# Forget-gate attention: values kept whole, even and odd key blocks weighed in the two column halves in fp32

## The chip, the cores and the metric

The kernel runs on one core of a Trainium2 chip. The metric is the device time of one execution in microseconds (us): the median of three runs, lower is better. Engines are named as in the profile: PE is the matmul engine, PEld its weight loads, DVE the vector engine, ACT the scalar engine, POOL and SP the other two (SP issues the DMAs).

## The reference, cut to what matters

Three blocks are chained over a sequence of 2048 rows of 1024. The change lies in the second block's forgetting attention, 8 heads of width 64:

```
q = rmsnorm(heads(...), q_g);  k = rmsnorm(heads(...), k_g);  v = heads(...)
c = cumsum(log_sigmoid(fl + b_f))                   # per head
s = einsum('bhqd,bhkd->bhqk', q, k) * 64**-0.5 + c[q] - c[k]
s = where(key <= query, s, -inf)
o = einsum('bhqk,bhkd->bhqd', softmax(s), v)        # all of it in fp32
```

## The kernel before, in words

The program is a sequence of stages, each with its own buffers. In a stage every engine has an instruction stream of its own, written out by hand or as a loop, and streams wait for one another only by semaphores. Two stages are touched.

**fox_project (tiles named fp_).** It runs over 16 tiles of 128 rows and computes q, k, v, the forget logits and the gate from split weights: fp32 data is held as a high part of type fp32r and a low part, the rest of it, and the products high by high, high by low and low by high are summed. For v, ACT copies half of a tile's values from PSUM to `vt` as the high part (L2178, L2188, which signal `v_high`), DVE subtracts it from PSUM for the low part (`low_of_v`, L2222, which signals `taken[2]` or `taken[3]`), and SP stores 128 x 1024 numbers, high and low interleaved per head (L2093). In the last tile DVE's stream has, after the first low part, the forget logits, the squares and scaling of q and k, and then the second low part; after the loop comes the cumulative sum of the logits.

**forgetting_attention (tiles named fa_).** Queries are taken in pairs of tiles j = 0 to 7 (256 queries; tile p = 0, 1 of the pair), and 8 heads in each: 64 pairs (j, head), numbered n. A pair has j + 1 "beats" of two key blocks each (k = 0 to j), 288 beats in all. PE's stream is fixed by `walk`, which merges three kinds of work:

- `score(n, p, c)`: scores of 128 queries by up to 512 keys into one of four PSUM banks (`sc`): one bf16 product that adds the forget term (L2500), at the diagonal a causal one (L2502), and two fp32r ones for the high and the low part of q (L2503, L2504). DVE takes the bank to `sm` with a running maximum (L2663, `topped`) and forms the negative top (L2666); ACT exponentiates in place (L2584, `p_ready`). Scores run 3 banks ahead of the beat that uses them.
- `turn(at)`: four 128x128 transposes of a beat (three at the diagonal) from `sm` into one of two PSUM banks `tp` (L2518). It first waits for `p_split` of the beat two before, which frees the bank. ACT copies `tp` to `pT.high` (L2611, `p_high`), then DVE subtracts it from `tp` for `pT.low` (L201, `p_split`).
- `weigh(at - 2)`: with stationary [v high, v low] of one key block and head, 128 columns, and P high (L2533) and P low (L2534) moving, so that PSUM rows 0 to 63 sum the products with v high and rows 64 to 127 those with v low. A beat off the diagonal has four such fp32r matmuls of 256 columns. A diagonal beat (k = j, "edge") has two of 256 and two of 128 columns, and for j = 0 a beat has six of 128.

At the end of a pair ACT copies `ov` to `oT` (L2619). At the end of each j, `turn_back` multiplies `oT` by `fold`, which transposes it back and adds the two halves of rows (L2560), and DVE divides and gates (L2688, L2690). Values are loaded two tiles at a time, 512 KB a tile (L2448).

Of the kernel before, what the change touches and what calls it, by code (L numbers as in the profile page):

```python
# [98 lines left out]
def heads(ap, n):  # L99

    return ap.rearrange("p (h d) -> p h d", h=n)
# [1918 lines left out]
def fox_project(nc, kept, w_in, q_g, k_g, b_f, masks, keys, values, cum3, queries, gates, raw=()):  # L2020


    with ExitStack() as ctx:
# [13 lines left out]
        gate2 = [sb(f"gate2{p}", [P, FX]) for p in range(2)]  # L2037
        vt = [sb(f"vt{p}", [P, FX_HEADS, 2, FX_DIM], F32R) for p in range(2)]
        sq = sb("sq", [P, 2 * FX])
# [17 lines left out]
        ms_ready, rms_ready, qk_ready, turned, qT_ready, kT_ready = (sem(n) for n in ("ms_ready", "rms_ready", "qk_ready", "turned", "qT_ready", "kT_ready"))  # L2057
        v_high = sem("v_high")
        stored, gate_stored, k_stored, v_stored = ([sem(f"{n}{p}") for p in range(2)] for n in ("stored", "gate_stored", "k_stored", "v_stored"))
# [7 lines left out]
        def _(sp):  # L2067
# [10 lines left out]
            def step(i, hi, pi, t, ht, pt):  # L2078
                if i is not None:
                    if not (isinstance(i, int) and i == TILES - 1):  # L2080
                        later = bass.ds((i + 1) * P if isinstance(i, int) else sp.snap((i + 1) * P), P)
                        need(sp, chunk_ready, 5 * i)
                        front.load(sp, later, 1 - pi)
                if t is not None:
                    rows = rows_of(sp, t)
                    sp.wait_ge(qT_ready, t + 1)
                    sp.dma_start(queries[rows, :], qT[pt][:]).then_inc(stored[pt], 16)
                    sp.wait_ge(kT_ready, 2 * t + 2)
                    sp.dma_start(keys[rows, :], kT[pt][:].rearrange("p h k -> p (h k)").bitcast(F32)).then_inc(k_stored[pt], 16)
                if i is not None:  # L2090
                    rows = rows_of(sp, i)
                    sp.wait_ge(taken[3], i + 1)
                    sp.dma_start(values[rows, :], vt[pi][:].rearrange("p h n d -> p (h n d)").bitcast(F32)).then_inc(v_stored[pi], 16)  # L2093
                    sp.wait_ge(taken[4], i + 1)
                    sp.dma_start(gates[rows, :], gate2[pi][:]).then_inc(gate_stored[pi], 16)
# [59 lines left out]
        def _(act):  # L2155
            act.wait_ge(set_up, 1)

            def step(i, hi, pi, t, ht, pt):
# [13 lines left out]
                if i is not None:  # L2172
# [4 lines left out]
                    act.copy(forget[:, bass.ds(i, 1), :], pj[2][:, HALF_V:HALF_V + FX_HEADS].unsqueeze(1))  # L2177
                    act.copy(vt[pi][:, 0:4, 0, :], heads(pj[2][:, 0:HALF_V], 4)).then_inc(v_high, 1)  # L2178
                    if isinstance(i, int) and i == TILES - 1:
# [7 lines left out]
                    act.wait_ge(chunk_ready, 5 * i + 4)  # L2187
                    act.copy(vt[pi][:, 4:8, 0, :], heads(pj[0][:, 0:HALF_V], 4)).then_inc(v_high, 1)  # L2188
                    act.wait_ge(chunk_ready, 5 * i + 5)
# [25 lines left out]
        def _(dve):  # L2215
            dve.wait_ge(set_up, 1)
            H = 2 * FX_HEADS

            def low_of_v(i, pi, n):
                dve.wait_ge(v_high, 2 * i + n + 1)  # L2220
                half = vt[pi][:, 4 * n:4 * n + 4]
                dve.tensor_tensor(half[:, :, 1], heads(pj[2 - 2 * n][:, 0:HALF_V], 4), half[:, :, 0].bitcast(F32), ALU.subtract).then_inc(taken[2 + n], 1)  # L2222

# [30 lines left out]
            def step(i, hi, pi, t, ht, pt):  # L2254
# [22 lines left out]
                if i is not None:  # L2277
                    need(dve, v_stored[pi], 16 * hi)
                    low_of_v(i, pi, 0)
                    if isinstance(i, int) and i == TILES - 1:  # L2280
                        forgets()
                        dve.wait_ge(taken[1], TILES)
                        squares(i, pi)
                        dve.wait_ge(ln_ready, 1)
                        dve.tensor_tensor(forget[:], fa[:], fe[:], ALU.add).then_inc(soft_ready, 1)
                        scale(i, pi)
                    low_of_v(i, pi, 1)
                    need(dve, gate_stored[pi], 16 * hi)
                    dve.wait_ge(tanh_ready, i + 1)
                    dve.scalar_tensor_tensor(gate2[pi][:], tanh[:], 1.0, pj[1][:], ALU.add, ALU.mult).then_inc(taken[4], 1)  # L2290
# [35 lines left out]
def forgetting_attention(nc, masks, keys_dram, values_dram, cum3, queries, gates, mixed):  # L2326
    with ExitStack() as ctx:
# [7 lines left out]
        keysT = sb("keysT", [P, FX_HEADS, SEQ], F32R)  # L2335
        values = sb("values", [P, TILES, FX_HEADS, 2 * FX_DIM], F32R)

# [7 lines left out]
        rden = sb("rden", [P, FX_HEADS])  # L2345
        pT = [Parts(s, f"pT{n}", [P, BANK]) for n in range(3)]
        oT = sb("oT", [P, FX_HEADS, 2 * P])
# [6 lines left out]
        q_here, q_high, q_ready, here, stored = ([sem(f"{n}{p}") for p in range(2)] for n in ("q_here", "q_high", "q_ready", "here", "stored"))  # L2354
        (scored, topped, neg_ready, p_ready, p_turned, p_high, p_split, weighed, ov_taken, o_ready) = (sem(n) for n in (
            "scored", "topped", "neg_ready", "p_ready", "p_turned", "p_high", "p_split", "weighed", "ov_taken", "o_ready"))
        k_here, v_here = ([sem(f"{n}{g}") for g in range(TWOS)] for n in ("k_here", "v_here"))
# [72 lines left out]
        def _(sp):  # L2430
# [15 lines left out]
            def load_values(j):  # L2446
                for t in (2 * j, 2 * j + 1):
                    sp.dma_start(values[:, t].rearrange("p h d -> p (h d)").bitcast(F32), values_dram[t * P:(t + 1) * P, :]).then_inc(v_here[j], 16)  # L2448

# [35 lines left out]
        def _(pe):  # L2485
# [20 lines left out]
            def turn(at):  # L2506
                n, k = beats[at]
                if k * 2 * P % EXP_COLS == 0:
                    pe.wait_ge(p_ready, soft_of[n, 1, k * 2 * P // EXP_COLS] + 1)
                need(pe, p_split, at - 1)  # L2510
                edge = k == n // FX_HEADS
# [9 lines left out]
            def weigh(at):  # L2521

                n, k = beats[at]
                j, h = divmod(n, FX_HEADS)
                if k == 0:
                    need(pe, ov_taken, n - 1)
                    if h == 0:
                        pe.wait_ge(v_here[j], 32)
                pe.wait_ge(p_split, at + 1)
                edge = k == j  # L2530
                parts, out = pT[at % 3], ov[n % 2]
                def both(m, src, dst, start, stop):
                    pe.matmul(out[:, dst], values[:, 2 * k + m, h, :], parts.high[:, src], start=start, stop=False)  # L2533
                    return pe.matmul(out[:, dst], values[:, 2 * k + m, h, :], parts.low[:, src], start=False, stop=stop)  # L2534

                if j == 0:
                    both(0, slice(0, P), slice(0, P), True, True)
                    both(0, slice(P, 2 * P), slice(P, 2 * P), True, False)
                    one = both(1, slice(2 * P, 3 * P), slice(P, 2 * P), False, True)
                elif edge:  # L2540
                    both(1, slice(2 * P, 3 * P), slice(P, 2 * P), False, False)
                    one = both(0, slice(0, 2 * P), slice(0, 2 * P), False, True)
                else:
                    both(0, slice(0, 2 * P), slice(0, 2 * P), k == 0, False)
                    one = both(1, slice(2 * P, 4 * P), slice(0, 2 * P), False, False)
                one.then_inc(weighed, 1)
# [19 lines left out]
        def _(act):  # L2566
# [38 lines left out]
            def beat(at):  # L2605
                if at < len(beats):
# [3 lines left out]
                    cols = (3 if k == n // FX_HEADS else 4) * P  # L2610
                    act.copy(pT[at % 3].high[:, 0:cols], tp[at % 2][:, 0:cols]).then_inc(p_high, 1)  # L2611
                if 0 <= at - 3 < len(beats):
# [14 lines left out]
        def _(dve):  # L2627
            dve.wait_ge(consts_in, 16 * CONSTS)
            dve.tensor_copy(ident16[:], ident[:])
            dve.tensor_tensor(fold[:], ident[:, 0:FX_DIM], ident[:, FX_DIM:P], ALU.add)  # L2630
            dve.tensor_copy(causal[:], sm[:, 0:P])
            dve.tensor_copy(pick[:].rearrange("p a b -> p (a b)"), sm[:, SEQ:SEQ + FX_HEADS * P]).then_inc(set_up, 1)
            dve.drain()
# [33 lines left out]

            def beat(at):
                at -= 1
                if 0 <= at < len(beats):  # L2670
                    n, k = beats[at]
                    dve.wait_ge(p_high, at + 1)
                    cols = (3 if k == n // FX_HEADS else 4) * P
                    pT[at % 3].take_low(dve, lambda ap: ap[:, 0:cols], tp[at % 2][:, 0:cols]).then_inc(p_split, 1)

            def finish(j, p):
# [15 lines left out]
            for half in range(2):  # L2692
                for p in range(2):
                    low_of_q(0, half, p)
            walk(top, beat, finish)

# [902 lines left out]
def build_program(nc, a, c, out):  # L3599
# [20 lines left out]
    rwkv_project(nc, x1, a["norm_g_2"], a["w_in_2"][0], RW_COLS + 3 * FX + FX_HEADS, par, c, packed, bonuses, totals, kept)  # L3620
    keys, values = scratch("keys_dram", [SEQ, FX_HEADS * P]), scratch("values_dram", [SEQ, 2 * FX])
    with ExitStack() as ctx:
# [62 lines left out]
```

## Time and profile before

| | |
|---|---|
| median of 3 runs | 4354.03 us (4351.99 to 4356.62) |
| the profiled execution, its own time | 4356.29 us |
| its span, first to last instruction | 4354.5 us |
| mean granted PE clock | 0.964 |
| forgetting_attention, first score to last weighing | 2567 to 3126 us of the span |
| fox_project | ends at about 2555 us |

A row of instructions grouped by line gives line, engine, operation, output <- inputs, tile of the array or shape, and the number; then busy time and the mean ns of one; then the idle time of the engine just before them with what ended it. A matmul's first input is the moving one. Durations of matmuls include their latency, so that neighbours overlap; the distance from start to start is what one costs in a stream. A plain fp32 matmul shows as two records, an fp32r or bf16 one as one. A few per cent of the matmul records are missing.

### The profile page before, as it was taken

The numbers are of one execution on the slowest core, as the hardware profiler recorded it, in microseconds if no ns is written. First come the engines' busy times: TensorE is split into PE (matmuls) and PEld (weight loads), VectorE is DVE, ScalarE is ACT, GpSimd is POOL, SyncE is SP. The second block draws the span as 40 slices with busy tenths as digits, with TensorE's granted clock in tenths as the row PEclk, the third lists the DMA queues.
The fourth block names the chain that finished last, engine by engine and source line by source line (L and its number), as shares of the span: only waits on it lengthen the run. The fifth ranks groups of instructions, "written<-read, shape, count | busy, mean of one in ns | idle before, by whom it ended". The sixth has DMA issues, their size and how long they took to land. (4 is left out here: it accounts for less than half of the span.)

```text
span 4354.5 us, 72180 instructions
## 1 busy us (share of the span) xinstructions
PE 4005.3 (92%) x27073; PEld 3353.5 (77%) x27130; DVE 2451.6 (56%) x5025; ACT 1477.3 (34%) x3249; POOL 500.1 (11%) x509
## 2 busy tenths in 40 slices
PE   8999799999799988999799978999898998999889
PEld 7888678887577767999788867778786776777677
DVE  5444545554566765777543347777634443777733
ACT  4333322222322223555411136666512111323221
POOL 0000012222000001222211100000000110122200
PEclk9999999999899998999799989999999999999989
DMA  4111411221534432122323244010235224332243
GB/s 154 51 67 63 148 57 65 71 71 54 197 123 135 144 108 84 58 65 70 122 104 113 113 146 134 20 40 11 74 130 180 107 103 152 112 104 92 92 140 119
DMA packets 218620, 434.76 MB, mean 100 GB/s; under 512 B 36803, under 2 KB 90692, under 8 KB 218278
## 3 DMA queue, kind: packets, MB, share of 16 engines
q1 hardware_dynamic: 218406, 431.89, 29.0%
q8 instruction: 136, 2.23, 0.2%
q14 instruction: 78, 0.64, 0.0%
HBM read 248.20 MB, written 146.93 MB: 91 GB/s over the span
## 5 line engine op out<-in xcount | busy, mean ns | idle before, releaser
L265 PE MATMUL rp_pj<-rp_w_high,rp_hT_high 128*128 128x512 f32 (+1 forms) x640 | 235.6, 377 | 24.0 <-DVE rp_gate L1458 17.5
L2663 DVE TENSOR_SCALAR_CACHE_REDUCE fa_sm<-fa_sc 128x512 f32<-128x512 f32 (+2 forms) x320 | 194.3, 609 | 92.8 <-PE fa_sc L2504 82.1
L265 PE MATMUL fp_pj<-fp_w_high,fp_hT_high 128*128 128x512 f32 (+2 forms) x640 | 216.9, 353 | 23.3 <-DMA fp_hT_low<-kept_low_dram 19.9
L266 PE MATMUL rp_pj<-rp_w_low,rp_hT_high 128*128 128x512 f32 (+1 forms) x640 | 230.4, 369 | 0.0
L266 PE MATMUL fp_pj<-fp_ahead_w_low,fp_hT_high 128*128 128x512 f32 (+2 forms) x640 | 214.6, 350 | 0.0
L265 PE MATMUL hg_pj<-hg_w_high,hg_hT_high 128*128 128x512 f32 x512 | 208.3, 407 | 5.7 <-DVE hg_w_low L255 5.7
L2611 ACT CAST fa_pT_high<-fa_tp 128x512 fp32r<-128x512 f32 (+1 forms) x288 | 161.1, 560 | 148.5 <-PE fa_tp L2518 146.3
L265 PE MATMUL rc_pj<-rc_w_high,rc_hT_high 128*128 128x512 f32 (+1 forms) x512 | 190.2, 379 | 17.0 <-DMA rc_ident<-const_ident 9.7
L2518 PE MATMUL fa_tp<-fa_ident,fa_sm 128*128 128x128 f32 x1088 | 176.1, 283 | 31.2 <-DVE fa_pT_low L201 14.5
L266 PE MATMUL hg_pj<-hg_w_low,hg_hT_high 128*128 128x512 f32 x512 | 201.2, 393 | 0.0
L201 DVE TENSOR_TENSOR fa_pT_low<-fa_tp,fa_pT_high 128x512 fp32r<-128x512 f32 (+1 forms) x288 | 188.9, 656 | 14.1 <-ACT fa_pT_high L2611 14.1
L2518 PEld LDWEIGHTS fa_tp<-fa_ident,fa_sm 128*128 128x128 f32 x1088 | 125.5, 142 | 91.7 <-DVE fa_pT_low L201 38.7
L2584 ACT ACTIVATE fa_sm<-fa_sm,fa_negtop 128x1024 f32<-128x1024 f32 (+4 forms) x192 | 173.7, 905 | 23.8 <-DVE fa_spare L2666 22.7
L2533 PE MATMUL fa_ov<-fa_pT_high,fa_values 128*128 128x256 f32 (+1 forms) x584 | 177.7, 326 | 0.1
L265 PEld LDWEIGHTS rp_pj<-rp_w_high,rp_hT_high 128*128 128x128 f32 x640 | 121.4, 190 | 61.3 <-ACT rp_hT_high L176 20.6
L265 PE MATMUL sw_pj<-sw_w_high,sw_hT_high 128*128 128x256 f32 (+1 forms) x512 | 151.6, 324 | 16.6 <-DMA sw_ident<-const_ident 14.0
L2503 PE MATMUL fa_sc<-fa_keysT,fa_qT_high 128*128 128x512 f32 (+2 forms) x320 | 164.1, 513 | 0.0
L265 PE MATMUL sh_pj<-sh_w_high,sh_hT_high 128*128 128x512 f32 x384 | 154.5, 402 | 6.7 <-ACT sh_hT_high L176 3.7
L2534 PE MATMUL fa_ov<-fa_pT_low,fa_values 128*128 128x256 f32 (+1 forms) x584 | 156.3, 284 | 0.0
L265 PEld LDWEIGHTS fp_pj<-fp_w_high,fp_hT_high 128*128 128x128 f32 x640 | 122.1, 191 | 39.4 <-DMA fp_hT_low<-kept_low_dram 20.1
L266 PE MATMUL sh_pj<-sh_ahead_w_low,sh_hT_high 128*128 128x512 f32 x384 | 150.8, 393 | 0.0
L269 PE MATMUL rp_pj<-rp_w_high,rp_hT_low 128*128 128x512 f32 (+1 forms) x640 | 143.4, 366 | 0.0
(586 smaller groups left out, 10538.2 us busy)
## 6 DMA issues: line engine op xcount, KB each, us to landing
rw_given<-rw_packed_dram SPq DMA_DIRECT2D x48, 512.0 KB, 3.7
rc_back<-rc_XB SPq DMA_DIRECT2D x48, 336.0 KB
rw_packed_dram<-rp_M SPq DMA_DIRECT2D x48, 256.0 KB, 2.6
rp_M<-rp_U SPq DMA_DIRECT2D x16, 728.0 KB, 4.7
hg_xt<-in_x SPq DMA_DIRECT2D x16, 512.0 KB, 3.6
kept_x_high_dram<-hg_hT_high SPq DMA_DIRECT2D x16, 512.0 KB, 3.4
kept_x_low_dram<-hg_hT_low SPq DMA_DIRECT2D x16, 512.0 KB, 4.2
sw_hT_high<-kept_x_high_dram SPq DMA_DIRECT2D x16, 512.0 KB, 3.6
```

What stands on the lines that cost most here:

```text
L201: return dve.tensor_tensor(part(self.low), whole, part(self.high).bitcast(F32), ALU.subtract)
L265: pe.matmul(out, hT.high[:, kc, :], high[:, kc, lo:hi], start=kc == 0, stop=False)
L266: pe.matmul(out, hT.high[:, kc, :], low[:, kc, lo:hi], start=False, stop=False)
L269: last = pe.matmul(out, hT.low[:, kc, :], high[:, kc, lo:hi], start=False, stop=kc == KC - 1)
L2503: pe.matmul(bank, qT[p].high[:, h, :], keysT[:, h, keys], start=False, stop=False)
L2518: one = pe.transpose(tp[at % 2][:, to:to + P], sm[:, block_at:block_at + P], ident[:])
L2533: pe.matmul(out[:, dst], values[:, 2 * k + m, h, :], parts.high[:, src], start=start, stop=False)
L2534: return pe.matmul(out[:, dst], values[:, 2 * k + m, h, :], parts.low[:, src], start=False, stop=stop)
L2584: act.activation(view, view, ACT.Exp, bias=negtop[:, unit(n, p) % 16:unit(n, p) % 16 + 1], accum_out=total[j % 2][p][:, i, h:h + 1]).then_ ...
L2611: act.copy(pT[at % 3].high[:, 0:cols], tp[at % 2][:, 0:cols]).then_inc(p_high, 1)
L2663: dve.tensor_scalar(sm[:, to:to + cols], bank_of(slot)[:, 0:cols], 0.0, NEG, ALU.add, ALU.max, accum_out=tops[:, four, c:c + 1]).then_inc( ...
```

## The change

`vt`, `values` and the scratch tensor in memory hold v whole in fp32, half as wide. `low_of_v` and `v_high` go; ACT's copies signal `taken[2]` and `taken[3]` themselves, SP waits for both. In the attention `pT` is one fp32 tile: ACT's copy signals `p_taken`, DVE's subtraction is gone, and DVE's `beat` is empty. `weigh` has one fp32 product per key block, with v of 64 columns stationary: the even block's goes to PSUM rows 0 to 63 and the odd one's to rows 64 to 127. `fold` is as before and now adds the even and the odd sum. For j = 0 a product with a tile of zeros (new, set once by DVE) fills the part that has no odd block.

```diff
@@ fox_project @@
-        vt = [sb(f"vt{p}", [P, FX_HEADS, 2, FX_DIM], F32R) for p in range(2)]
+        vt = [sb(f"vt{p}", [P, FX_HEADS, FX_DIM]) for p in range(2)]
+                    sp.wait_ge(taken[2], i + 1)
                     sp.wait_ge(taken[3], i + 1)
-                    act.copy(vt[pi][:, 0:4, 0, :], heads(pj[2][:, 0:HALF_V], 4)).then_inc(v_high, 1)
+                    act.copy(vt[pi][:, 0:4, :], heads(pj[2][:, 0:HALF_V], 4)).then_inc(taken[2], 1)
-                    act.copy(vt[pi][:, 4:8, 0, :], heads(pj[0][:, 0:HALF_V], 4)).then_inc(v_high, 1)
+                    act.copy(vt[pi][:, 4:8, :], heads(pj[0][:, 0:HALF_V], 4)).then_inc(taken[3], 1)
-                    need(dve, v_stored[pi], 16 * hi)
-                    low_of_v(i, pi, 0)
                     if isinstance(i, int) and i == TILES - 1:
+                        dve.wait_ge(taken[2], TILES)
                         forgets()
...
-                    low_of_v(i, pi, 1)
@@ forgetting_attention @@
-        values = sb("values", [P, TILES, FX_HEADS, 2 * FX_DIM], F32R)
+        values = sb("values", [P, TILES, FX_HEADS, FX_DIM])
+        zeros = sb("zeros", [P, P])
-        pT = [Parts(s, f"pT{n}", [P, BANK]) for n in range(3)]
+        pT = [sb(f"pT{n}", [P, BANK]) for n in range(3)]
@@ turn @@
-                need(pe, p_split, at - 1)
+                need(pe, p_taken, at - 1)
@@ weigh @@
-                pe.wait_ge(p_split, at + 1)
-                edge = k == j
-                parts, out = pT[at % 3], ov[n % 2]
-                def both(m, src, dst, start, stop):
-                    pe.matmul(out[:, dst], values[:, 2 * k + m, h, :], parts.high[:, src], start=start, stop=False)
-                    return pe.matmul(out[:, dst], values[:, 2 * k + m, h, :], parts.low[:, src], start=False, stop=stop)
+                pe.wait_ge(p_taken, at + 1)
+                edge, moving = k == j, pT[at % 3]
+                def product(m, src, dst, start, stop, what=moving):
+                    part = slice(m * FX_DIM, (m + 1) * FX_DIM)
+                    return pe.matmul(ov[n % 2][part, dst], values[:, 2 * k + m, h, :], what[:, src], start=start, stop=stop)
                 if j == 0:
-                    both(0, slice(0, P), slice(0, P), True, True)
-                    both(0, slice(P, 2 * P), slice(P, 2 * P), True, False)
-                    one = both(1, slice(2 * P, 3 * P), slice(P, 2 * P), False, True)
-                elif edge:
-                    both(1, slice(2 * P, 3 * P), slice(P, 2 * P), False, False)
-                    one = both(0, slice(0, 2 * P), slice(0, 2 * P), False, True)
+                    product(1, slice(0, P), slice(0, P), True, True, zeros)
+                product(0, slice(0, 2 * P), slice(0, 2 * P), k == 0, edge)
+                if edge:
+                    one = product(1, slice(2 * P, 3 * P), slice(P, 2 * P), k == 0, True)
                 else:
-                    both(0, slice(0, 2 * P), slice(0, 2 * P), k == 0, False)
-                    one = both(1, slice(2 * P, 4 * P), slice(0, 2 * P), False, False)
+                    one = product(1, slice(2 * P, 4 * P), slice(0, 2 * P), k == 0, False)
                 one.then_inc(weighed, 1)
@@ ACT @@
-                    act.copy(pT[at % 3].high[:, 0:cols], tp[at % 2][:, 0:cols]).then_inc(p_high, 1)
+                    act.copy(pT[at % 3][:, 0:cols], tp[at % 2][:, 0:cols]).then_inc(p_taken, 1)
@@ DVE @@
-            def beat(at):
-                at -= 1
-                if 0 <= at < len(beats):
-                    n, k = beats[at]
-                    dve.wait_ge(p_high, at + 1)
-                    cols = (3 if k == n // FX_HEADS else 4) * P
-                    pT[at % 3].take_low(dve, lambda ap: ap[:, 0:cols], tp[at % 2][:, 0:cols]).then_inc(p_split, 1)
-            walk(top, beat, finish)
+            walk(top, lambda at: None, finish)
```

## Rows read from the trace of the kernel before

**Rows 1.** The page's first part: each engine's busy time, share, instructions.

```profile
PE 4005.3 (92%) x27073; PEld 3353.5 (77%) x27130; DVE 2451.6 (56%) x5025; ACT 1477.3 (34%) x3249; POOL 500.1 (11%) x509
```

**Rows 2.** Windows of the attention: stretch, length, busy time by engine, clock, DMA.

```profile
2567.00:2630.00 63.00, 46.65 (x281) 40.82 (x285) 34.00 (x147) 32.00 (x94) 0.00 (x0) 0.73 0.76 219
2630.00:3127.00 497.00, 477.62 (x3233) 392.34 (x3287) 385.72 (x1118) 331.17 (x674) 0.00 (x0) 1.00 0.12 36
```

**Rows 3.** Waits, 2630 to 3127: waiter, releaser, total us, times, longest.

```profile
PEld fa_tp L2518 <- DVE fa_pT_low L201: 37.5, 96, 2.1
PEld fa_tp L2518 <- issue: 24.5, 50, 1.4
ACT fa_sm L2584 <- DVE fa_spare L2666: 15.6, 23, 1.8
```

**Rows 4.** Timeline of PE, one beat of j = 7: start, us, what.

```profile
3064.45 0.39 PE L2504 MATMUL fa_sc<-fa_keysT,fa_qT_low 128*128 128x512 f32 x1
3064.68 0.60 PE L2518 MATMUL fa_tp<-fa_ident,fa_sm 128*128 128x128 f32 x4
3065.04 0.36 PE L2533 MATMUL fa_ov<-fa_pT_high,fa_values 128*128 128x256 f32 x1
...
3065.61 0.39 PE L2500 MATMUL fa_sc<-cum,fa_pick 128*128 128x512 bf16 x1
...
3066.07 0.40 PE L2504 MATMUL fa_sc<-fa_keysT,fa_qT_low 128*128 128x512 f32 x1
3066.41 0.63 PE L2518 MATMUL fa_tp<-fa_ident,fa_sm 128*128 128x128 f32 x4
3066.80 0.37 PE L2533 MATMUL fa_ov<-fa_pT_high,fa_values 128*128 128x256 f32 x1
```

**Rows 5.** Timeline of PE's weight loads around the same beat.

```profile
3064.48 0.56 PEld L2518 LDWEIGHTS fa_tp<-fa_ident,fa_sm 128*128 128x128 f32 x4
```

**Rows 6.** Timeline of ACT: ends of two heads of j = 7.

```profile
3064.20 0.38 ACT L2619 COPY fa_oT<-fa_ov 128x256 f32<-128x256 f32 x1
3078.00 0.38 ACT L2619 COPY fa_oT<-fa_ov 128x256 f32<-128x256 f32 x1
```

**Rows 7.** Instructions by line and shape, 2565 to 3140: DVE's subtraction, ACT's copy.

```profile
L201 DVE TENSOR_TENSOR fa_pT_low<-fa_tp,fa_pT_high 128x512 fp32r<-128x512 f32 x224 | 153.5, 686 | 12.8 <-ACT fa_pT_high L2611 12.8
L2611 ACT CAST fa_pT_high<-fa_tp 128x512 fp32r<-128x512 f32 x224 | 130.8, 585 | 134.7 <-PE fa_tp L2518 132.9
```

**Rows 8.** Timeline of PE in the first block's window attention, fp32 of 64 columns.

```profile
1085.88 0.40 PE L848 MATMUL sw_sc<-sw_wo_high,sw_mixT_low 128*128 128x512 f32 x1
1086.21 1.95 PE L880 MATMUL sw_ov<-sw_pT,sw_vr 128*64 128x256 f32 x16
1088.09 0.50 PE L846 MATMUL sw_sc<-sw_wo_high,sw_mixT_high 128*128 128x512 f32 x1
```

**Rows 9.** Timeline of PE in the third block, a pair in two column halves.

```profile
3823.80 0.65 PE L3323 MATMUL rc_b<-rc_S,rc_qT 128*64 128x256 f32 x4
3824.29 0.61 PE L3327 MATMUL rc_b<-rc_S,rc_CT 128*64 128x128 f32 x8
```

**Rows 10.** Timeline of PE in the first block: 64 columns, then full width.

```profile
501.65 1.09 PE L481 MATMUL hg_rest_o<-hg_S,hg_qdT 128*64 128x128 f32 x16 [1.30 <-DVE hg_S L611]
502.68 1.16 PE L484 MATMUL hg_rest_o<-hg_v,hg_A 128*128 128x128 f32 x8
```

**Rows 11.** Timeline of PE in the third block: one column half twice running.

```profile
3677.84 0.45 PE L2999 MATMUL sh_pooled<-sh_window,sh_PU 128*64 128x128 f32 x4 [0.46 <-ACT sh_PU L3054]
...
3678.54 0.44 PE L3000 MATMUL sh_pooled<-sh_window_prev,sh_pu_prev 128*64 128x128 f32 x4
```

**Rows 12.** Timeline of fox_project's last tile, DVE.

```profile
2533.30 0.42 DVE L2222 TENSOR_TENSOR fp_vt<-fp_pj,fp_vt 128x256 fp32r<-128x256 f32 x1 [1.05 <-ACT fp_vt L2178]
2533.82 0.29 DVE L2246 TENSOR_TENSOR fp_forget<-fp_forget,fp_bias 128x128 f32<-128x128 f32 x1
```

**Rows 13.** DMA issues, 2550 to 3140: count, KB each, us to landing.

```profile
fa_values<-values_dram SPq DMA_DIRECT2D x16, 512.0 KB, 6.8
```

More of the change, by code:

```diff
@@ L2057, in fox_project @@
         ms_ready, rms_ready, qk_ready, turned, qT_ready, kT_ready = (sem(n) for n in ("ms_ready", "rms_ready", "qk_ready", "turned", "qT_ready", "kT_ready"))
-        v_high = sem("v_high")
         stored, gate_stored, k_stored, v_stored = ([sem(f"{n}{p}") for p in range(2)] for n in ("stored", "gate_stored", "k_stored", "v_stored"))
@@ L2091, in step @@
                     rows = rows_of(sp, i)
+                    sp.wait_ge(taken[2], i + 1)
                     sp.wait_ge(taken[3], i + 1)
-                    sp.dma_start(values[rows, :], vt[pi][:].rearrange("p h n d -> p (h n d)").bitcast(F32)).then_inc(v_stored[pi], 16)
+                    sp.dma_start(values[rows, :], vt[pi][:].rearrange("p h d -> p (h d)")).then_inc(v_stored[pi], 16)
                     sp.wait_ge(taken[4], i + 1)
@@ L2217, in _ @@
             H = 2 * FX_HEADS
[L2219 to L2222, printed above, removed]
             def squares(t, pt):
@@ L2354, in forgetting_attention @@
         q_here, q_high, q_ready, here, stored = ([sem(f"{n}{p}") for p in range(2)] for n in ("q_here", "q_high", "q_ready", "here", "stored"))
-        (scored, topped, neg_ready, p_ready, p_turned, p_high, p_split, weighed, ov_taken, o_ready) = (sem(n) for n in (
-            "scored", "topped", "neg_ready", "p_ready", "p_turned", "p_high", "p_split", "weighed", "ov_taken", "o_ready"))
+        (scored, topped, neg_ready, p_ready, p_turned, p_taken, weighed, ov_taken, o_ready) = (sem(n) for n in (
+            "scored", "topped", "neg_ready", "p_ready", "p_turned", "p_taken", "weighed", "ov_taken", "o_ready"))
         k_here, v_here = ([sem(f"{n}{g}") for g in range(TWOS)] for n in ("k_here", "v_here"))
@@ L2447, in load_values @@
                 for t in (2 * j, 2 * j + 1):
-                    sp.dma_start(values[:, t].rearrange("p h d -> p (h d)").bitcast(F32), values_dram[t * P:(t + 1) * P, :]).then_inc(v_here[j], 16)
+                    sp.dma_start(values[:, t].rearrange("p h d -> p (h d)"), values_dram[t * P:(t + 1) * P, :]).then_inc(v_here[j], 16)
             load_q(0, 0)
@@ L2631, in _ @@
             dve.tensor_copy(causal[:], sm[:, 0:P])
+            dve.memset(zeros[:], 0.0)
             dve.tensor_copy(pick[:].rearrange("p a b -> p (a b)"), sm[:, SEQ:SEQ + FX_HEADS * P]).then_inc(set_up, 1)
@@ L3620, in build_program @@
     rwkv_project(nc, x1, a["norm_g_2"], a["w_in_2"][0], RW_COLS + 3 * FX + FX_HEADS, par, c, packed, bonuses, totals, kept)
-    keys, values = scratch("keys_dram", [SEQ, FX_HEADS * P]), scratch("values_dram", [SEQ, 2 * FX])
+    keys, values = scratch("keys_dram", [SEQ, FX_HEADS * P]), scratch("values_dram", [SEQ, FX])
     with ExitStack() as ctx:
```

## The prediction

> **What bounds the kernel now.** The page's engine line comes first: PE is busy 92% of the span, DVE 56% [rows 1]. Then the windows of the attention. From 2630 to 3127 PE is busy 477.6 of 497 us at full granted clock, DVE 386, ACT 331; before that, 2567 to 2630, PE has 46.7 of 63 at a mean clock of 0.73, while the first loads come in [rows 2]. So the attention goes by PE's stream. PE's busy time counts latencies twice over, so the waits are read next: the weight loads of `turn`'s transposes wait 37.5 us in all for DVE's subtraction, 96 times, and 24.5 us for "issue", 50 times [rows 3]. Last, the timeline of one beat gives the prices, from start to start. There [rows 4] the transposes take 3064.68 to 3065.04, the four weighing products up to 3065.61, the scores up to 3066.07, and a score's last product is followed by transposes after 0.23 without a wait (3064.45 to 3064.68) and after 0.34 with one (3066.07 to 3066.41). A beat without a wait is therefore 3066.07 + 0.23 - 3064.68 = 1.62 us.
>
> **Part 1: DVE's subtraction goes (288 times, 189 us with the 64 short ones).** A 128x512 one takes 0.686 us [rows 7]. DVE isn't the bound, so this is worth only what PE waits for it. Two readings. (a) Waits: 37.5 + 24.5 = 62.0 us over 146 waits; without a wait the first weight load runs 0.20 ahead of the first transpose [rows 4, 5], so 146 x 0.20 = 29 us of it is no loss, 33 is. A beat that has waited also loses the load's lead: transposes to weighing take 0.39 in place of 0.36 [rows 4], 146 x 0.03 = 4. Sum 37. (b) Heads: two heads of j = 7 end 13.80 us apart [rows 6]; 8 beats of 1.62 are 12.96, so 0.84 is waiting, 0.105 a beat, 30 us over 288 beats. Stretch (a) begins at 2630, so some 3 us for the beats before it come on top: 30 to 40 in all. I take 36, nearer to (a), since (b) knows one group of heads only. What is late next on `turn` is ACT's copy (0.585 us [rows 7]), which ends before the subtraction starts; with ACT busy 331 of 497 us it is done a beat earlier than needed. I count all 36 as saved.
>
> **Part 2: the products.** Before, from weighing's first record to the next operation 0.57 us (3065.04 to 3065.61), and weighing's first record comes 0.03 after the last transpose starts (four transposes in 0.36, one each 0.107), so last transpose to next operation is 0.60. After, a beat has two plain fp32 products of 128 rows by 64 columns. The trace has this form three times:
> - window attention, eight of 256 columns in alternating column halves: from 1086.21 to the next operation at 1088.09, 1.88 us; with 0.213 each (16 records at 0.107), 1.71, the rest is 0.17, of which 0.05 is the first weight load and 0.12 a pause before the full-width form returns [rows 8];
> - a pair of exactly the new shape: 3823.80 to 3824.29, 0.49 = 0.05 + 2 x 0.213 + 0.01 [rows 9];
> - eight of 128 columns, 501.65 to 502.68: 1.03 = 0.05 + 8 x 0.107 + 0.12 [rows 10].
>
> So one costs 0.213 per 256 columns, no more than two fp32r records, and changing from 64 columns to full width costs 0.12. The way in: L848 streams 512 columns, 0.213 from 1085.88, and the 64-column form starts at 1086.21, 0.12 after that [rows 8].
>
> A regular beat after: last transpose 0.05, pause 0.12, load 0.05, products 2 x 0.213 = 0.43, pause 0.12: 0.77 against 0.60, +0.17. There are 280 beats from j = 1, 56 of them at the diagonal: 224 x 0.17 = 38.1. A diagonal beat has 256 and 128 columns: 0.05 + 0.12 + 0.05 + 0.32 + 0.12 = 0.66; before it took, by the same reading as the regular one (its four fp32r records are bound by the weight loads, not by the columns), 0.58: 56 x 0.08 = 4.5. For j = 0, 0.77 against six records of about 0.11 plus the 0.03, some 0.70: 8 x 0.07, under 1. Cost: 43 us. Bounds of the two pauses together: 0 (pauses that hide behind the short transposes, which no row shows) and 0.34 (all of the 0.17 of [rows 8, 10] is pause, both ways); over 288 beats that is -69 to +29 on this term. I take 0.24, since [rows 8, 10] agree on the way out and [rows 8] has both ways.
>
> One rule of the skill speaks against this. The Trainium skill's "FP8 and Floating Point Precision", section TensorE Precision Notes, says that true fp32 takes four passes through the array. The full-width fp32 row does: its eight records take (1.16 - 0.29) / 7 = 0.124 each, 0.25 for 128 columns [rows 10]. The 64-column rows do not, with 0.107 [rows 8 to 11]. By the rule alone a product of 256 columns would cost 0.43, and the sum would be that of rival 3.
>
> **Part 3: the rest.** In the last tile of fox_project the chain to the end runs over DVE: the first subtraction (0.42) stands ahead of the forget logits, which now wait for ACT's copy alone [rows 12]. That is 0.5 at most; the second one stands beside other work. In the loop PE has no wait for either, and SP's added wait is for a copy that comes a chunk earlier than the one it waited for already. Loads of values halve (512 KB a tile, 6.8 us to landing [rows 13]). Queries that come in beside the first ones may land up to 1 us sooner. The zeros are one short DVE instruction in a stretch in which DVE waits. Together -1.5, bounds -3 and 0.
>
> **Sum.** +43 - 36 - 1.5 = +5.5 us on the profiled execution's 4356.3, which is 2.3 over the median of the runs: 4354 + 5 = 4359. DVE loses 189 us of work and PE gains a little: a large change with a small result. Its own range: 43 +- 9 and 36 +- 5 make 4349 to 4370.
>
> **Rivals.**
> 1. Faster: a pause is not paid in this sequence. The last transpose has 128 columns, and its end may already be past when weighing's weights are asked for. For it: each transposes' weight load and stream already run one after the other here (0.107 each), so there is slack. Against: the way in of [rows 8] stands behind a stream of 512 columns, and the way out of [rows 10] behind one of 128, alike. Without the way in, 224 x 0.05 - 56 x 0.04 = 9 in place of 43: 4354 + 9 - 37.5 = 4326. Without both, 224 x -0.07 - 56 x 0.16 = -25: 4292.
> 2. Slower: PE goes on waiting at `turn`, now for ACT. ACT's stream is in order, an exponential of 1024 columns stands ahead of a copy, and ACT itself waits 15.6 us for DVE's tops [rows 3]. If half of the 36 stays, 4359 + 18 = 4377. It decides where a copy ends later than two beats (3.2 us) after its transposes. Against: DVE, freed, gives the tops sooner, and ACT is idle a third of the stretch.
> 3. Slower by far: the 64-column product costs its full passes. Then each 256 columns cost 0.213 more: 224 x 0.43 + 56 x 0.32 + 8 x 0.43 = 118, 4477. For alternating halves the 1.88 us for eight excludes it [rows 8]. A milder form: the cheap price comes from both halves running at once, so that at the diagonal the 128 columns of one half hide nothing of the other's: 56 x 0.107 = 6, 4365. Against it: one half is used twice running, 16 records in 3678.54 + 0.44 - 3677.84 = 1.14 with latency, still 0.107 for 128 columns [rows 11]. The Trainium skill's "TensorEngine Tiling (Array Packing)", section Key Properties, has different tiles work in parallel, which would be this form.
>
> **Chances.** The sum 0.48, rival 1 0.25, rival 2 0.20, rival 3 0.07 in both forms. A measurement of this kernel tells about 0.2%, 8.7 us, from no change. The sum lies mostly inside (0.34), at times above (0.12), seldom below (0.02). Rival 1 is faster, rivals 2 and 3 nearly all slower. Faster 0.26, same 0.38, slower 0.36. The range reaches to 4338, into rival 1's partial pauses, and to 4380, past rival 2; what is left out is rival 1 in full and rival 3.
>
> **What would show it.** In the timeline of PE: last transpose to weighing's first record 0.17 and not 0.03; two pairs of records 0.26 and 0.22 apart; the next operation 0.77 after the last transpose. No waits of `turn` for DVE, and few for ACT. Heads of j = 7: 13.80 - 0.84 + 7 x 0.17 + 0.08 = 14.2 us. DVE busy 189 us less. It would be wrong if those heads are under 13.7 (pauses hidden), or if `turn`'s waits for ACT's copy sum to over 10 us.

## The result and the profile after

The changed kernel takes 4365.7 us (median of 15 runs, 4357.8 to 4374.8); the kernel before took 4356.3 beside it (15 runs, 4347.3 to 4362.5). The ratio is 1.0024, 95% interval 1.0016 to 1.0031: 7 to 14 us slower, where +5 was forecast. The profiled execution of the changed kernel took 4364.9 (span 4363.0); that of before 4356.3 (span 4354.5). One execution of experiment 8 took 6743 us at a mean granted clock of 0.55 and is left out of its numbers.

The page's engine line, against [rows 1]: DVE gave up 175 us, PE has 24 more.

```profile
PE 4029.5 (92%) x27073; PEld 3267.3 (75%) x27130; DVE 2276.6 (52%) x4706; ACT 1477.8 (34%) x3249; POOL 499.9 (11%) x509
```

The windows of the attention, against [rows 2]; it now ends 9 us later. From 2630 on PE is busy 99% of the time where it was 96%. In the first 63 us DMA has a little less to do and the mean granted clock is 0.83 where it was 0.73.

```profile
2567.00:2630.00 63.00, 47.38 (x310) 33.75 (x314) 28.58 (x140) 34.93 (x103) 0.00 (x0) 0.83 0.73 199
2630.00:3136.00 506.00, 502.66 (x3202) 312.67 (x3254) 229.10 (x838) 328.49 (x665) 0.00 (x0) 1.00 0.10 30
```

The waits from 2630 to 3140 (waiter, releaser, total us, times, longest), against [rows 3]. The 62 us of weight loads of `turn` (now L2512) have shrunk to 3.5 and 2.3. A new row is there: weighing's first weight load waits for nothing that the profile shows, 0.17 us each time, in nearly every beat. That is the pause on the way in. The first weight load of a score (L2494) has new rows too, of which the larger names DVE. That isn't a wait for DVE. The load stands idle for 0.385 us by the median whether the row names DVE or "issue", the scores begin 0.585 after weighing in both cases, and where the row names DVE its read had ended 0.12 before the load began, by the median. It is time in which the products are still streaming, and the pause on the way out.

```profile
DVE fa_sm L2655 <- PE fa_sc L2498: 222.0, 235, 2.0
...
PEld fa_sc L2494 <- DVE fa_sm L2655: 76.8, 200, 0.4
PEld fa_ov L2528 <- issue: 44.9, 267, 0.2
...
PEld fa_sc L2494 <- issue: 23.2, 68, 0.4
ACT fa_sm L2575 <- DVE fa_spare L2658: 15.6, 21, 2.0
...
PEld fa_tp L2512 <- issue: 3.5, 9, 0.4
PEld fa_tp L2512 <- ACT fa_pT L2602: 2.3, 1, 2.3
```

The timeline of PE, one regular beat of j = 7, against [rows 4]. Transposes to weighing take 0.52 (was 0.36), weighing to the scores 0.59 (0.57), and the beat is 3075.48 - 3073.68 = 1.80 (1.62).

```profile
3073.68 0.60 PE L2512 MATMUL fa_tp<-fa_ident,fa_sm 128*128 128x128 f32 x4
3074.20 0.65 PE L2528 MATMUL fa_ov<-fa_pT,fa_values 128*64 128x256 f32 x4
3074.79 0.39 PE L2494 MATMUL fa_sc<-cum,fa_pick 128*128 128x512 bf16 x1
...
3075.48 0.38 PE L2512 MATMUL fa_tp<-fa_ident,fa_sm 128*128 128x128 f32 x2
```

The weight loads around that place, against [rows 5]: the load of weighing no longer runs ahead of its product. Both begin at 3074.20.

```profile
3073.45 0.59 PEld L2512 LDWEIGHTS fa_tp<-fa_ident,fa_sm 128*128 128x128 f32 x4
3074.20 0.20 PEld L2528 LDWEIGHTS fa_ov<-fa_pT,fa_values 128*64 128x64 f32 x4 [0.17 <-issue]
```

ACT's copies of oT, against [rows 6]: two heads of j = 7 end 14.37 apart (13.80 before, 14.2 forecast).

```profile
3072.99 0.38 ACT L2610 COPY fa_oT<-fa_ov 128x256 f32<-128x256 f32 x1
...
3087.36 0.38 ACT L2610 COPY fa_oT<-fa_ov 128x256 f32<-128x256 f32 x1
```

Such copies give a table of where the time goes: from the first score to the start of the last oT copy of each pair of query tiles j, in us, one profiled execution of each kernel. `e1` and `e5` are experiments below: the kernel before without DVE's subtraction, and the changed kernel with it.

| end of j | 0 | 1 | 2 | 3 | 4 | 5 | 6 | 7 |
|---|---|---|---|---|---|---|---|---|
| before | 39.1 | 79.8 | 127.2 | 189.8 | 263.3 | 351.0 | 451.7 | 559.1 |
| after | 33.2 | 74.7 | 124.3 | 185.6 | 262.4 | 352.6 | 458.3 | 568.0 |
| e1 | 38.3 | 77.0 | 122.7 | 177.3 | 246.1 | 326.7 | 421.3 | 520.3 |
| e5 | 34.1 | 76.8 | 127.0 | 193.0 | 271.7 | 365.2 | 473.4 | 586.5 |

After gains 5.9 us in the first pair and loses it again from j = 4 on. The whole attention is 9.0 longer. The span is 8.5 longer: the first score comes 0.7 later, and what follows the attention takes 1.2 less.

### The profile page after: what moved, and what is told of

Its sections match the earlier page's. It is cut to its first block and busy times, and to the rows that moved or that the text cites. A ratio compares the mean times of both kernels' runs of the same rounds, so it can differ in the third digit from the quotient of the medians.

```text
span 4363.0 us, 71861 instructions
## 1 busy us (share of the span) xinstructions
PE 4029.5 (92%) x27073; PEld 3267.3 (75%) x27130; DVE 2276.6 (52%) x4706; ACT 1477.8 (34%) x3249; POOL 499.9 (11%) x509
## 5 line engine op out<-in xcount | busy, mean ns | idle before, releaser
L2602 ACT COPY fa_pT<-fa_tp 128x512 f32<-128x512 f32 (+1 forms) x288 | 160.9, 559 | 160.6 <-PE fa_tp L2512 157.6
L2528 PE MATMUL fa_ov<-fa_pT,fa_values 128*64 128x256 f32 (+1 forms) x1152 | 188.4, 394 | 0.0
L2512 PE MATMUL fa_tp<-fa_ident,fa_sm 128*128 128x128 f32 x1088 | 168.3, 275 | 14.2 <-ACT fa_pT L2602 8.9
L2512 PEld LDWEIGHTS fa_tp<-fa_ident,fa_sm 128*128 128x128 f32 x1088 | 133.8, 141 | 46.7 <-ACT fa_sm L2575 13.3
L266 PEld LDWEIGHTS rp_pj<-rp_w_low,rp_hT_high 128*128 128x128 f32 x640 | 122.5, 191 | 19.4
L266 PEld LDWEIGHTS fp_pj<-fp_ahead_w_low,fp_hT_high 128*128 128x128 f32 x640 | 122.2, 191 | 14.8
```

What stands on the lines that cost most here:

```text
L266: pe.matmul(out, hT.high[:, kc, :], low[:, kc, lo:hi], start=False, stop=False)
L2512: one = pe.transpose(tp[at % 2][:, to:to + P], sm[:, block_at:block_at + P], ident[:])
L2528: return pe.matmul(ov[n % 2][part, dst], values[:, 2 * k + m, h, :], what[:, src], start=start, stop=stop)
L2602: act.copy(pT[at % 3][:, 0:cols], tp[at % 2][:, 0:cols]).then_inc(p_taken, 1)
```

## The experiments

**1. DVE's subtraction alone.** The kernel before without DVE's beat; PE waits for ACT's copy, and P high is streamed twice.

```
-                need(pe, p_split, at - 1)
+                need(pe, p_high, at - 1)
...
-                    return pe.matmul(out[:, dst], values[:, 2 * k + m, h, :], parts.low[:, src], start=False, stop=stop)
+                    return pe.matmul(out[:, dst], values[:, 2 * k + m, h, :], parts.high[:, src], start=False, stop=stop)
...
-            walk(top, beat, finish)
+            walk(top, lambda at: None, finish)
```

> The kernel before with DVE's subtraction for P low left out; PE waits for ACT's copy alone, and P high moves twice in place of P high and P low, so that PE streams as much as before (the output is P high counted twice). It measures what PE's waits for the subtraction are worth. Theory (prediction, part 1): 36 us, bounds 30 to 40: 4356 - 36 = 4320, heads of j = 7 near 13.0 us. Rival (PE goes on waiting at the transposes, now for ACT's copy): half stays, 4338. Rival (the waits cost nothing, PE catches up elsewhere): 4356.

Measured: 4317.0 (4312.8 to 4317.9, 4 runs) against 4356.7, ratio 0.991 (0.9896 to 0.9925): -40 us, 38.8 of it in the attention. The waits from 2630 to 3088 show ACT's copy once:

```profile
PEld fa_tp L2518 <- ACT fa_pT_high L2611: 2.4, 1, 2.4
PEld fa_tp L2518 <- ACT fa_sm L2584: 2.2, 1, 2.2
```

The wait for the subtraction was worth all that the trace of before said, at the top of the bounds (the interval of the ratio is 33 to 45 us), and nothing took its place. Rival 2 falls.

**2. The subtraction kept.** The changed kernel, in which DVE again subtracts ACT's copy `pT` from the transposed P in `tp`, into a tile that nobody reads, and PE waits for that.

```
+                    dve.wait_ge(p_taken, at + 1)
+                    dve.tensor_tensor(spent[at % 3][:, 0:cols], tp[at % 2][:, 0:cols], pT[at % 3][:, 0:cols], ALU.subtract).then_inc(p_split, 1)
...
-                need(pe, p_taken, at - 1)
+                need(pe, p_split, at - 1)
```

> The changed kernel with DVE's subtraction put back into a tile that nobody reads, and PE waiting for it as before. Theory: a changed beat is 1.80 us against 1.62, so the 0.105 us a beat that PE waited before is mostly covered by the longer beat: 0 to 15 us over the changed kernel (4366), 4366 to 4381. Rival: the wait is a lag that each beat pays whatever its length: all 36 us come back, 4402.

Measured: 4383.9 (4377.3 to 4390.9, 5 runs), ratio 1.0064 (1.0051 to 1.0078): 18 over the changed kernel, a little above the 0 to 15 expected and half of the 40 of experiment 1. The waits from 2630 to 3120:

```profile
PEld fa_tp L2513 <- issue: 15.3, 42, 0.9
...
PEld fa_tp L2513 <- DVE fa_spent L2667: 11.2, 30, 1.0
```

There are 72 of them where before had 146 [rows 3], 26.5 us where before had 62.0. A beat that is 0.2 longer hides half of the same wait. So the two parts don't simply add: -40 and then +49, or +27 for the products first and then -18; the net of +9 or +10 is the same both ways.

**3. One change of form for two beats.** The changed kernel, with the products of two beats issued together on every second beat (four P tiles, ACT's oT copies moved along). Its pauses halve in number; all else is kept.

```
-                if 0 <= at - 2 < len(beats):
-                    weigh(at - 2)
+                if at % 2:
+                    for b in (at - 3, at - 2):
+                        if 0 <= b < len(beats):
+                            weigh(b)
```

> The changed kernel with the products of two beats issued one after the other, after every second beat's transposes (four P tiles in place of three). The number of changes between full width and column halves is halved. Theory (0.12 us into the halves, 0.12 out, 0.05 for the first weight load): 144 x 0.24 to 0.29 = 35 to 42 us less than the changed kernel, 4324 to 4331; if the two halves run at once, the hole in a diagonal beat is partly filled too, up to 6 us more. Rival (the products themselves are what costs): 4366. Rival (products in a lump delay scores and the waits come back): above 4350.

Measured: 4328.2 (4322.4 to 4332.1, 5 runs), ratio 0.9932 (0.992 to 0.9945): -38 against the changed kernel, as expected. Heads of j = 7 end 13.35 apart, 1.02 less for four changes of form fewer: 0.255 each. The timeline of PE:

```profile
3062.48 0.49 PE L2512 MATMUL fa_tp<-fa_ident,fa_sm 128*128 128x128 f32 x3
3062.90 1.08 PE L2528 MATMUL fa_ov<-fa_pT,fa_values 128*64 128x256 f32 x8
3063.91 0.39 PE L2494 MATMUL fa_sc<-cum,fa_pick 128*128 128x512 bf16 x1
```

From the last transpose (0.21 after 3062.48) to the next operation are 1.22 for four products; 4 x 0.213, 0.05 for the transpose and 0.05 for the load leave 0.27 for the two pauses. The 0.255 is what one change there and back fewer saves, the first weight load of the group included. The Trainium skill's "TensorEngine Tiling (Array Packing)", section Key Properties, says that a change of tiling mode drains the engine; the trace agrees in that weighing's first weight load no longer runs ahead (both begin at 3074.20 above).

**4. The same pairing before the change.** It was meant as the control of experiment 3: without column halves there is no pause to save.

```
+                if at % 2:
+                    for b in (at - 3, at - 2):
```

> Control: the kernel before with the same pairing of beats, no column halves. Theory: no pause to save; only the first load after the transposes (0.20 against 0.12 us from start to start) is saved half the time, 144 x 0.08 = 12 us, less what PE waits more for the third P tile: 4345 to 4366. Rival (the gain of pairing has nothing to do with the column halves): the same 35 to 42 us, 4318.

Measured: 4387.7 (4378.3 to 4393.4, 6 runs), ratio 1.0071 (1.0057 to 1.0084), above all that was expected. It isn't a control, since there are still three P tiles where experiment 3 has four. The waits from 2630 to 3140 show ACT waiting for weighing to free a tile, and the transposes then wait for DVE longer than in [rows 3]:

```profile
ACT fa_pT_high L2613 <- PE fa_ov L2534: 113.7, 115, 2.9
...
PEld fa_tp L2518 <- DVE fa_pT_low L201: 77.9, 108, 1.2
```

**5. The control, with room.** Experiment 1 with pairing and four P tiles, of the high part alone (streamed twice).

```
-        pT = [Parts(s, f"pT{n}", [P, BANK]) for n in range(3)]
+        pT = [sb(f"pT{n}", [P, BANK], F32R) for n in range(4)]
```

> Control: the kernel before without the subtraction (P high moves twice, so the output is P high counted twice), and with the products of two beats issued together over four P tiles. Full width all through. Theory: pairing saves only the first load's exposure after the transposes, 144 x 0.08 = 12 us less than the same without pairing (4317): 4305. Rival (pairing saves as much without column halves): 38 us as with them, 4279.

Measured: 4309.4 (4303.5 to 4314.3, 4 runs), ratio 0.9898 (0.9883 to 0.9913): 7.5 less than experiment 1, where experiment 3 brought 38. Here 12 were expected. The intervals of the two ratios overlap, and two heads of j = 7 end 12.68 apart against 12.80 in experiment 1. So pairing at full width saves 0.03 us a pair of beats by the heads and 0.05 by the medians. Of experiment 3's 0.255, some 0.2 belongs to the change of form.

**6. Both products in one half.** The changed kernel, in which even and odd key blocks both go to the lower column half. From j = 1 on the number and length of the products stay, and the pauses stay. The product of zeros for j = 0 goes, and ACT's oT copies take 64 rows.

```
-                    part = slice(m * FX_DIM, (m + 1) * FX_DIM)
+                    part = slice(0, FX_DIM)
```

> The changed kernel with the even and the odd block's products both in the lower column half (PSUM rows 0 to 63), adding to one sum; the upper rows of oT are zero, the zeros product for j = 0 goes. It tells whether the price of 0.213 us per 256 columns belongs to one fp32 product of 64 columns or to two that run at once in different halves. Theory 1 (rival 3's milder form: one alone takes four passes, two halves run at once): each beat's pair takes 4 x 0.107 more, 224 x 0.43 + 56 x 0.21 + some = 108 to 112 us over the changed kernel: 4474 or more, next operation 1.0 us after weighing's first record. Theory 2 (the prediction's: a 64-column product is that cheap by itself): 4366, and 6 less at diagonal beats.

Measured: 4473.9 (4466.5 to 4479.4, 4 runs), ratio 1.0266 (1.0251 to 1.0282): 108 us over the changed kernel, as theory 1 had it. The timeline of PE, four records as above:

```profile
3102.01 1.08 PE L2528 MATMUL fa_ov<-fa_pT,fa_values 128*64 128x256 f32 x4
3103.02 0.39 PE L2494 MATMUL fa_sc<-cum,fa_pick 128*128 128x512 bf16 x1
```

Weighing to the scores takes 1.01 here and 0.59 there, 0.42 more. A product of 256 columns costs 0.43 by itself, and the two halves hide one behind the other. The 0.43 is four times 0.107, the half of what 512 columns of one fp32r product take [rows 8]. That is the four passes of true fp32 of the Trainium skill's "FP8 and Floating Point Precision", section TensorE Precision Notes, and the tiles working in parallel of the Trainium skill's "TensorEngine Tiling (Array Packing)", section Key Properties: both agree with these rows.

The windows of 0.04 us of the changed kernel's weighing alone show the same at the diagonal (window, length, PE's busy time with the records in flight, PEld's, clock, DMA). The odd half has 128 columns there, the even one 256. Two records start together. The third, the odd half's second, follows after about 0.17 and the fourth after about 0.27 (0.05 of each is the first weight load's). From 3071.06 on one is left, with nothing beside it, by the modelled ends. That one is the even half's, while `weighed` is signalled by the odd half's product. ACT's copy of oT starts at 3072.99, well behind both; no run tests whether the signal covers the other half.

```profile
3070.60:3070.64 0.04, 0.04 (x2) 0.04 (x2) 1.00 0.00 0
...
3070.74:3070.78 0.04, 0.04 (x3) 0.04 (x2) 1.00 0.00 0
...
3070.86:3070.90 0.04, 0.04 (x4) 0.00 (x0) 1.00 2.07 410
...
3071.06:3071.10 0.04, 0.04 (x1) 0.00 (x0) 1.00 0.00 0
```

**7. The hole filled.** If the short half only leaves a hole, more work in it costs nothing. The changed kernel, with a product of zeros over 128 columns added to the odd half at each of the 56 diagonals from j = 1.

```
+                elif edge:
+                    product(1, slice(0, P), slice(0, P), False, False, zeros)
```

> The changed kernel with one more product at each diagonal beat from j = 1 on: v by 128 columns of zeros into the odd half's empty part, 56 in all, so that both halves move 256 columns. Theory 1 (halves run at once, the diagonal beat has a hole): nothing, 4366, and the diagonal beat keeps its 0.58 us from weighing's first record to the next operation. Theory 2 (products add up): 56 x 0.107 = 6 us more, 4372, and 0.69 us there.

Measured: 4366.4 (4360.8 to 4373.1, 10 runs), ratio 1.0028 (1.0019 to 1.0037), against 1.0024 without it. A diagonal beat's weighing, with six records, takes 0.59 (3062.75 to 3063.34), as long as a regular one. The four records of a diagonal beat without the zeros take 0.58 by the median.

```profile
3062.75 0.32 PE L2528 MATMUL fa_ov<-fa_zeros,fa_values 128*64 128x128 f32 x1
3062.76 0.43 PE L2528 MATMUL fa_ov<-fa_pT,fa_values 128*64 128x256 f32 x1
3062.91 0.27 PE L2528 MATMUL fa_ov<-fa_zeros,fa_values 128*64 128x128 f32 x1
3063.02 0.38 PE L2528 MATMUL fa_ov<-fa_pT,fa_values 128*64 128x128 f32 x3
3063.34 0.39 PE L2494 MATMUL fa_sc<-cum,fa_pick 128*128 128x512 bf16 x1
```

**8. Four beats together.** As experiment 3, and from j = 3 on the products of four beats together, with six P tiles.

```
+            small = [b for b in (w - 3, w - 2) if 0 <= b < min(FOUR, len(beats))]
+            large = [b for b in range(w - 5, w - 1) if FOUR <= b < len(beats)] if w % 4 == 1 else []
```

> As the kernel with two beats at once, but from j = 3 on the products of four beats are issued together (six P tiles). Theory (a change into the halves and back costs 0.24 to 0.29 us): 240 beats from j = 3, so 60 changes fewer, 14 to 17 us less than with two (4328): 4311 to 4314, the best so far. Rival (the lumps starve DVE of scores or PE waits at the transposes): 4328 or more.

Measured: 4316.9 (4311.6 to 4320.4, 4 runs), ratio 0.9914 (0.9899 to 0.9929). That is 11 less than experiment 3, where 14 to 17 were expected; where the rest went is open. Heads of j = 7 end 12.85 apart, 0.50 less than in experiment 3 for two changes fewer: 0.25 again. This is the fastest version that leaves nothing out: 0.9% faster than before, 49 us faster than the changed kernel. Eight products (16 records) take 1.91:

```profile
3046.06 1.94 PE L2537 MATMUL fa_ov<-fa_pT,fa_values 128*64 128x256 f32 x16
3047.97 0.59 PE L2506 MATMUL fa_sc<-fa_keysT,fa_qT_high 128*128 128x512 f32 x1
```

## Why the forecast came out as it did

The place and the direction of both large terms were right, and their sizes within 12%. The net is +8.6 between the profiled executions and +9.4 between the medians, not +5.5. It lies that near partly by luck: single steps were off by -4, +6, +7 and -5, and these partly cancel. By the prediction's own steps:

- **Part 1, the waits: -36 forecast, -40 measured** (experiment 1). Reading (a), the waits less the load's lead, gave 37 and the stretch before it 3. The prediction took 36 between this and reading (b), from one group of heads, which was the poorer one by the table's 38.8. The interval of experiment 1, 33 to 45, doesn't tell 36 from 40.
- **Part 2, the products: +43 forecast, +47.8 measured** (the table, after against experiment 1; the medians' +49 has part 3 in it). Three errors that partly cancel stand behind it. From j = 1 on it is (568.0 - 33.2) - (520.3 - 38.3) = 52.8, ten more than forecast. The next two points give 13 by their beats, 3 more than the ten; that stays open.
  - *The diagonal: +0.08 forecast, +0.20 measured.* The step that failed is the 0.32 for a pair of 256 and 128 columns, that is "one costs 0.213 per 256 columns" taken as the price of one product. It is the price of a product whose partner runs in the other half. The pair takes as long as its longer member, 0.43: 56 x 0.107 = 6. Rival 3's milder form was true, and I had given both forms 0.07, because of [rows 11]. Its forecast, 4365, lies within 1 us of the measured time, but by luck: the other errors happen to cancel. [rows 11] was misread. The kernel issues L2999 and then L3000 for one column half, then the same two for the other half. The trace starts four records of L2999, those of both halves, before the first of L3000. So the halves ran side by side there too, out of the order of issue, and 0.107 for 128 columns is again the price of half a pair. The timeline of before between the two lines shown there:

```profile
3677.84 0.45 PE L2999 MATMUL sh_pooled<-sh_window,sh_PU 128*64 128x128 f32 x4 [0.46 <-ACT sh_PU L3054]
3678.11 0.40 PE L3000 MATMUL sh_pooled<-sh_window_prev,sh_pu_prev 128*64 128x128 f32 x4
3678.32 0.44 PE L2999 MATMUL sh_pooled<-sh_window,sh_PU 128*64 128x128 f32 x4
```

  - *The regular beat: +0.17 forecast, +0.20 measured*: 224 x 0.03 = 7. By the median beat from 2940 to 3110, transposes to the scores take 0.53 + 0.585 after (1.10 forecast), and 0.355 + 0.56 in experiment 1 and in beats of before without a wait, where my single beat of [rows 4] had 0.36 + 0.57. Experiment 1's regular beat is 1.60, not 1.62. It is a term of hundredths times 224; it should have come from many beats.
  - *The first pair: some +1 less 1 forecast, -5 measured* (33.2 against experiment 1's 38.3). It isn't the subtraction, since experiment 5's kernel in the table (e5, with it) has 34.1. All kernels with whole values end the first pair after 31.7 to 34.9, those with values of double width after 36.3 to 41.6. From the first score to 2600 the changed kernel has a DMA share of 0.84 and a granted clock of 0.79; before and experiment 1 have 0.98 and 0.65. The clocks part from 20 to 30 us after the first score: it is 0.51 before and 0.53 in experiment 1, about the lower of its two levels (1.2 and 2.4 GHz), and 0.97 in the changed kernel. The DMA shares there are 1.03, 0.96 and 0.57. Whether the loads landing sooner or the clock that follows brings the 5 us is open.
- **Part 3: -1.5 forecast, -1.0 measured.** The last tile of fox_project, against [rows 12]: the forget logits begin 0.48 after ACT's copy, which begins at 2534.58; before it was 1.00 (2532.82 to 2533.82). From that copy to the first score are 33.3 us (34.4 before).

```profile
2535.06 0.29 DVE L2241 TENSOR_TENSOR fp_forget<-fp_forget,fp_bias 128x128 f32<-128x128 f32 x1 [1.04 <-ACT fp_vt L2178]
```

- **Sum**, from the profiled executions: -38.8 + 47.8 - 1.0 = +8.0, against the 8.6 between them; the medians' -40 + 49 = +9 has part 3 within the 49.
- **Rival 1** (pauses not paid) falls: they stand in the changed kernel's waits, and experiments 3 and 8 took away 0.25 per change, of which experiment 5 leaves some 0.2 to the change itself. **Rival 2** falls by experiment 1. **Rival 3 in full** falls for the pair, and is true for a product whose other half stands empty (experiment 6).
- The marks that were set: last transpose to the next operation 0.20 + 0.585 = 0.79 (0.77 forecast), by the median; the heads 14.37 (14.2), most of the rest being the diagonal's 0.12; DVE 175 us less (189 forecast; that is a sum of single durations, and the engine line counts overlapping ones once: DVE's time in the two windows of the attention fell by 162).

## What to carry over

A stream of TensorE that goes to column halves pays for each change of form, so ask how many products can share one change before asking whether the products are cheaper: the same change was +0.2% with one beat to a change, -0.7% with two, -0.9% with four. Price a product in a column half by what runs in the other half. A group of records with one line number may be several products: compare the order of the records with the order in which the kernel issues them. And what a removed wait is worth depends on the beat around it: 40 us at 1.6 us a beat, 18 at 1.8.

## What the runs showed of the hardware

- In two column halves, fp32 products with 64 stationary columns and 256 moving take 0.43 us for the pair; in one half 0.85 for the same two (experiment 6). At the diagonal 128 more columns in the short half cost nothing (experiment 7).
- A product in one half can start before an earlier issued one in the other half: four records of L2999 start before any of L3000 (3677.84 and 3678.11 in the trace of before).
- One change from full width to column halves and back fewer saves 0.25 us (experiments 3 and 8), of which 0.03 to 0.05 are saved by pairing at full width too (experiment 5). In the waits the way in shows as an "issue" of 0.17 before the weight load.
